# Feed-forward gate and up with tokens as rows instead of columns

## The diff under test

Gate and up are computed like the down block, with the activations stationary and the weights moving (`piece`), so tokens come out on the partitions and a chunk's 512 hidden columns along the row. Each of the two then fills one accumulator pair for a whole block instead of two pairs for half a block. ScalarE applies Silu straight from PSUM with the norm's factor `r3` as its scale. VectorE multiplies the up result in PSUM by `r3` and by the gate in one instruction for each token tile. TensorE transposes the product (eight 128 x 128 transposes a chunk, two banks), and the split into `fhi` and `flo` reads these banks. The half sums, the scaling by `rbc3`, GpSimd's product and the broadcast that made `rbc3` are dropped. The weights of gate and up are loaded in rows of 512 columns instead of 256.

```diff
@@ TensorE
+            def product_group(bank, k):
+                for m in range(2):
+                    for i in range(TT):
+                        done = nc.tensor.transpose(bank[:, m * TOK + i * P:m * TOK + (i + 1) * P],
+                                                   fprod[:, i, (2 * k + m) * P:(2 * k + m + 1) * P], ident)
+                done.then_inc(aux_ready, 1)
...
             with pe.Fori(0, LOOPS) as i:
                 g0 = 8 * Q_LOOP + 24 * i
                 for j in range(8):
                     m = j // 2
                     if j == 0:
-                        pe.wait_ge(stat_ready, G_FF + i + 1)
-                    if j in (0, 2):
-                        pe.wait_ge(ff_gate_sum, 2 * i + 3 + m)
+                        pe.wait_ge(stat_ready, G_FF + 2 * i + 2)
+                        pe.wait_ge(ff_up, i + 1)
+                    if j == 2:
+                        pe.wait_ge(ff_silu, i + 2)
...
                 for j in range(8):
-                    if j in (0, 4):
-                        pe.wait_ge(down_added, 4 * i + 3 + j // 4)
+                    if j == 0:
+                        pe.wait_ge(down_added, 4 * i + 3)
                     pe.wait_ge(lo_ready, g0 + 8 + j + 1)
-                    piece_summed(j % 4, (U_LOOP + j // 4) % 2, hboth, 4 * (j % 4))
-                for j in range(8):
-                    if j in (0, 4):
-                        pe.wait_ge(ff_up_sum, 2 * i + 3 + j // 4)
+                    piece(j % 4, j == 0, j == 7, acc[(U_LOOP + 4) % 2], h_stat, 2 * j)
+                for j in range(8):
+                    if j == 0:
+                        pe.wait_ge(down_added, 4 * i + 4)
+                    if j == 4:
+                        pe.wait_ge(ff_up, i + 2)
+                        for k in range(2):
+                            product_group(ff_bank[k], k)
                     pe.wait_ge(lo_ready, g0 + 16 + j + 1)
-                    piece_summed(j % 4, (U_LOOP + j // 4) % 2, hboth, 4 * (j % 4))
+                    piece(j % 4, j == 0, j == 7, acc[(U_LOOP + 5) % 2], h_stat, 2 * j)
...
@@ the weights' queue
                 quad(Q_LOOP + 3 * i, row_block(wdn, i * CW))
-                halved_block(Q_LOOP + 1 + 3 * i, wgu, DFF + (i + 1) * CW)
-                halved_block(Q_LOOP + 2 + 3 * i, wgu, (i + 2) * CW)
+                quad(Q_LOOP + 1 + 3 * i, column_block(wgu, DFF + (i + 1) * CW))
+                quad(Q_LOOP + 2 + 3 * i, column_block(wgu, (i + 2) * CW))
...
@@ ScalarE
-            def gate_silu(i):
-
-                if isinstance(i, int) and i == 0:
-                    act.wait_ge(ff_gate_sum, 2)
-                else:
-                    act.wait_ge(ff_out, i)
-                nc.scalar.activation(fgate[:], fgate[:], ACT.Silu).then_inc(ff_silu, 1)
+            def gate_silu(pieces, par):
+
+                act.wait_ge(piece_used, pieces)
+                for i in range(TT):
+                    done = nc.scalar.activation(fgate[:, i, :], acc[par][i], ACT.Silu, scale=r3[:, i:i + 1])
+                done.then_inc(ff_silu, 1)
 
             def ff_stat(i, buf):
 
-                act.wait_ge(ff_up, i + 1)
-                nc.scalar.activation(fhi[buf][:], fprod[:], ACT.Copy).then_inc(stat_hi, 1)
+                for k in range(2):
+                    act.wait_ge(aux_ready, use["ff", 0] + 2 * i + k)
+                    nc.scalar.activation(fhi[buf][:, 2 * k:2 * k + 2, :], aux[(use["ff", k] - 1) % 2][:], ACT.Copy).then_inc(stat_hi, 1)
...
                 for j in range(8):
                     split(q0, j)
-                    if j == 4:
-                        gate_silu(i + 1)
+                    if j == 2:
+                        act.wait_ge(ff_up, i + 1)
+                        gate_silu(8 * q0, (U_LOOP - 1) % 2)
...
                 for j in range(8):
                     split(q0 + 2, j)
-                    if j == 4:
+                    if j == 6:
                         ff_stat(i + 1, 0)
...
@@ VectorE
-            def up_times_gate(i):
-
-                dve.wait_ge(ff_up_sum, 2 * i + 2)
-                dve.wait_ge(ff_gate, i + 1)
-                nc.vector.tensor_tensor(fprod[:], fprod[:], fgate[:], ALU.mult).then_inc(ff_up, 1)
+            def up_times_gate(i, pieces, par):
+
+                dve.wait_ge(piece_used, pieces)
+                dve.wait_ge(ff_silu, i + 1)
+                if not isinstance(i, int) or i:
+                    dve.wait_ge(stat_ready, G_FF + 2 * i)
+                for t in range(TT):
+                    done = nc.vector.scalar_tensor_tensor(fprod[:, t, :], acc[par][t], r3[:, t:t + 1], fgate[:, t, :], ALU.mult, ALU.mult)
+                done.then_inc(ff_up, 1)
...
                 for j in range(8):
                     split(q0 + 2, j)
                     if j == 2:
-                        half_sum(fprod, U_LOOP + 5, 1, 8 * q0 + 16, ff_up_sum)
-                    if j == 3:
-                        up_times_gate(i + 1)
-                    if j == 5:
+                        up_times_gate(i + 1, 8 * q0 + 16, (U_LOOP + 4) % 2)
+                    if j == 7:
                         ff_stat(i + 1, 0)
-                    if j == 6:
-                        dve.wait_ge(ff_up, i + 2)
-                        half_sum(fgate, U_LOOP + 6, 0, 8 * q0 + 20, ff_gate_sum)
...
@@ GpSimd
-            with pool.Fori(0, FF_CHUNKS) as i:
-                pool.wait_ge(ff_silu, i + 1)
-                nc.gpsimd.tensor_tensor(fgate[:], fgate[:], dims(rbc3[:], [0, 4], [1, TOK]), ALU.mult).then_inc(ff_gate, 1)
```

More of the change, by code:

```diff
@@ L73 @@
 TURNED = {key: n + 1 for n, key in enumerate(TURNED_ORDER)}
-U_WOUT, U_MIX, U_WO2, U_FF, U_LOOP = 19, 44, 68, 72, 77
-U_TAIL = U_LOOP + 8 * LOOPS
+U_WOUT, U_MIX, U_WO2, U_FF, U_LOOP = 19, 44, 68, 72, 75
+U_TAIL = U_LOOP + 6 * LOOPS
 def use_of(b, half=0):
@@ L256, in build @@
         gfin = place("gfin", [P, D], at=o_r + 32768)
-        fgate = place("fgate", [P, 4, TOK], at=o_ybuf)
-        fprod = place("fprod", [P, 4, TOK], at=o_ybuf + 4096)
-        rbc3 = place("rbc3", [P, TOK], at=o_ybuf + 10240)
+        fgate = place("fgate", [P, TT, CW], at=o_ybuf)
+        fprod = place("fprod", [P, TT, CW], at=o_ybuf + 4096)
         sqj = place("sqj", [P, CW], at=o_ybuf + 8192)
@@ L341, in build @@
         h2_added, h2sq, h2var, h2rstd = sem("h2_added"), sem("h2sq"), sem("h2var"), sem("h2rstd")
-        ff_out, ff_silu, ff_gate, ff_up = sem("ff_out"), sem("ff_silu"), sem("ff_gate"), sem("ff_up")
-        ff_gate_sum, ff_up_sum = sem("ff_gate_sum"), sem("ff_up_sum")
+        ff_silu, ff_up = sem("ff_silu"), sem("ff_up")
         down_added, half_added = sem("down_added"), sem("half_added")
@@ L369, in use_taken @@
                 return h2_added, n - U_WO2 + 1
-            return ((ff_gate_sum, 2), (ff_up_sum, 1), (ff_up_sum, 2))[n - U_FF]
+            return (ff_silu, 1)
         def late(pe, q, j, transpose_group, aux_bank, aux_used):
@@ L576, in broadcast_r @@
                 done.then_inc(aux_ready, 1)
-                aux_used(name, (rbc_ready, {"rbc": 1, "rbc2": 2, "rbc3": 3}[name]))
+                aux_used(name, (rbc_ready, {"rbc": 1, "rbc2": 2}[name]))
             def x_stat(kt, i):
@@ L846, in _ @@
                         pe.wait_ge(stat_ready, G_H2 + j + 2)
[L847 to L852, removed]
+                    if c == 2 and j == 4:
+                        pe.wait_ge(ff_up, 1)
+                        for k in range(2):
+                            bank = aux_bank()
+                            product_group(bank, k)
+                            aux_used(("ff", k), (stat_ready, G_FF + k + 1))
+                    if j == 0:
+                        pe.wait_ge(*use_taken(U_FF + c - 2))
                     pe.wait_ge(lo_ready, g + 1)
-                    if c == 0:
-                        piece_turned(j, acc[n % 2], hhi, hlo)
-                    else:
-                        piece_summed(g % 4, n % 2, hboth, 4 * (j % 4))
+                    piece(g % 4, j == 0, j == 7, acc[(U_FF + c) % 2], h_stat, 2 * j)
             def f_stat(buf):
                 return lambda kt, i: (fhi[buf][:, kt, i * P:(i + 1) * P], flo[buf][:, kt, i * P:(i + 1) * P])
+            ff_bank = [aux[(use["ff", k] - 1) % 2] for k in range(2)]
             with pe.Fori(0, LOOPS) as i:
@@ L875, in _ @@
                 for j in range(8):
-                    if j in (0, 4):
-                        pe.wait_ge(down_added, 4 * i + 3 + j // 4)
+                    if j == 0:
+                        pe.wait_ge(down_added, 4 * i + 3)
                     pe.wait_ge(lo_ready, g0 + 8 + j + 1)
-                    piece_summed(j % 4, (U_LOOP + j // 4) % 2, hboth, 4 * (j % 4))
+                    piece(j % 4, j == 0, j == 7, acc[(U_LOOP + 4) % 2], h_stat, 2 * j)
                 for j in range(8):
-                    if j in (0, 4):
-                        pe.wait_ge(ff_up_sum, 2 * i + 3 + j // 4)
+                    if j == 0:
+                        pe.wait_ge(down_added, 4 * i + 4)
```

(94 more changed lines are left out.)

## The computation

```python
D_MODEL, SEQ, D_FF = 2048, 256, 5632

def swiglu(h, w_gate_up, w_down):
    gu = h @ w_gate_up                              # (256, 2048) @ (2048, 2 * 5632)
    gate, up = gu[..., :D_FF], gu[..., D_FF:]
    return (jax.nn.silu(gate) * up) @ w_down        # (256, 5632) @ (5632, 2048)

def second_block(x, ...):
    ...
        x = x + merged @ w_out[l]
        x = x + swiglu(rms_norm(x, norm_ffn[l]), w_gate_up[l], w_down[l])
    return rms_norm(x, norm_final)
```

## The kernel as it stood

| | |
|---|---|
| median of 3 runs | 1806.49 us (1806.15 to 1806.64) |
| profiled execution | 1806.06 us, span 1804.0 us |
| TensorE matmul (PE) | 1774.8 us busy, 98% of the span |
| TensorE weight load (PEld) | 1533.8 us, 85% |
| VectorE (DVE) | 1106.4 us, 61% |
| ScalarE (ACT) | 814.0 us, 45% |
| GpSimd (POOL) | 148.3 us, 8% |
| TensorE clock granted | 0.993 of full speed on average |
| weights' DMA queue | 320.31 MB, 55.0% of 16 engines' span |

### One profiled run, no edit

The page is one execution under the profiler, slowest core; times in us unless marked ns, Lnnn a source line. Parts: engine busy times, 40 slices in busy tenths (PEclk is TensorE's granted clock), DMA queues, the critical chain, the costliest instruction groups (busy, mean ns, idle before and its releaser), DMA issues.

```text
span 1804.0 us, 24698 instructions
## 1 busy us (share of the span) xinstructions
PE 1774.8 (98%) x9943; PEld 1533.8 (85%) x9943; DVE 1106.4 (61%) x1316; ACT 814.0 (45%) x1135; POOL 148.3 (8%) x156
## 2 busy tenths in 40 slices
PE   7999999999999999999999999999999999999997
PEld 7999777888798888888888898888888888888886
DVE  4545765555666467567776556666666666666666
ACT  5334566544443544444444444444444334444343
POOL 0104463000000023000000000000000000000000
PEclk8999999999999999999999999999999999999999
DMA  9554434455486545566665556555555555555552
GB/s 326 183 175 146 140 126 133 137 190 191 142 259 192 156 146 160 160 184 187 190 190 197 185 176 210 191 194 186 190 191 186 186 186 186 186 187 185 191 185 90
DMA packets 253949, 324.67 MB, mean 180 GB/s; under 512 B 6048, under 2 KB 189984, under 8 KB 253344
## 3 DMA queue, kind: packets, MB, share of 16 engines
q1 hardware_dynamic: 251616, 320.31, 55.0%
q10 hardware_dynamic: 2256, 3.28, 0.6%
HBM read 321.47 MB, written 2.10 MB: 179 GB/s over the span
## 4 chain that ended last, share of the span: by engine, by line
issue 61%; PE 32%; POOL 2%; SPq 1%; ACT 1%; DVE 1%; DMA 1%; POOLq 0%; DVEq 0%
PE acc L498 5%; PE acc L500 5%; PE acc L499 5%; PE acc L538 4%; PE acc L539 2%; PE acc L526 2%; PE acc L527 2%; PE acc L525 2%; PE aux L665 1%; DMA raw<-w_in 1%; PE scores L616 1%; PE aux L642 1%; ACT whi L1036 0%; PE acc L512 0%; PE acc L514 0%
## 5 line engine op out<-in xcount | busy, mean ns | idle before, releaser
L1405 DVE TENSOR_TENSOR wlo<-raw,whi 128x1024 fp32r<-128x1024 f32 x591 | 735.7, 1246 | 575.6 <-ACT whi L1036 574.6
L1036 ACT ACTIVATE whi<-raw 128x1024 fp32r<-128x1024 f32 x591 | 625.4, 1060 | 760.7 <-PE acc L539 448.5
L538 PE MATMUL acc<-hboth,whi 128*128 128x512 f32 x2176 | 768.9, 398 | 0.0
L539 PE MATMUL acc<-hboth,wlo 128*128 128x256 f32 x2176 | 608.7, 280 | 0.0
L538 PEld LDWEIGHTS acc<-hboth,whi 128*128 128x128 f32 x2176 | 408.7, 188 | 99.4 <-issue 1.7
L539 PEld LDWEIGHTS acc<-hboth,wlo 128*128 128x128 f32 x2176 | 410.6, 189 | 0.4
L498 PE MATMUL acc<-whi,fhi 128*128 128x512 f32 x352 | 137.3, 390 | 0.0
L500 PE MATMUL acc<-whi,flo 128*128 128x512 f32 x352 | 137.1, 390 | 0.0
L499 PE MATMUL acc<-wlo,fhi 128*128 128x512 f32 x352 | 137.0, 389 | 0.0
L525 PE MATMUL acc<-xboth,whi 128*128 128x272 f32 x320 | 93.6, 293 | 7.1 <-DVE wlo L1405 7.1
L526 PE MATMUL acc<-xboth,whi 128*128 128x272 f32 x320 | 93.6, 292 | 0.0
(11 more groups left out here) (261 smaller groups left out, 2330.9 us busy)
## 6 DMA issues: line engine op xcount, KB each, us to landing
raw<-w_in SPq DMA_DIRECT2D x115, 1024.0 KB, 5.5
raw<-w_gate_up SPq DMA_DIRECT2D x88, 1024.0 KB, 5.0
raw<-w_down SPq DMA_DIRECT2D x44, 1024.0 KB, 5.1
raw<-w_out SPq DMA_DIRECT2D x32, 1024.0 KB, 5.2
raw<-w_branch_a SPq DMA_DIRECT2D x8, 1024.0 KB, 5.7
raw<-w_branch_b SPq DMA_DIRECT2D x8, 1024.0 KB, 5.7
xres<-x SPq DMA_DIRECT2D x1, 2048.0 KB, 16.0
bias<-rel_rows ACTq DMA_DIRECT2D x2, 1024.0 KB, 9.0
```

What stands on the lines that cost most here:

```text
L538: nc.tensor.matmul(o.rearrange("p (s t) -> p s t", t=TOK), hi, both[:, :, kt, 0:TOK], start=kt == 0, stop=False)
L539: done = nc.tensor.matmul(o[:, 0:TOK], lo, both[:, 0, kt, 0:TOK], start=False, stop=kt == tiles - 1)
L1036: nc.scalar.activation(whi[:, j % 4], raw[:, j // 2, 2 * (j % 2):2 * (j % 2) + 2, :], ACT.Copy).then_inc(hi_ready, 1)
L1405: nc.vector.tensor_tensor(wlo[:, j % 4], raw[:, j // 2, 2 * (j % 2):2 * (j % 2) + 2, :], whi[:, j % 4].bitcast(F32), ALU.subtract).then_in ...
```

## Forecast, written ahead of the run

The prediction took TensorE to bound the feed-forward stretch: 1806.5 us, less 19 for gate and up pieces, plus 10 for transposes, gives 1797.5 us, between 1793.5 and 1801.5.

## On the chip

Run time went down by 0.52%.

The kernel with the change takes 1796.92 us (median; 1796.41 to 1797.51), the kernel before 1806.49 us. The ratio is 0.9948 with a 95% interval of 0.9935 to 0.996: faster by half a per cent. The prediction was 1797.5 us.

The account below looks back on a forecast made before the run.

Parts of the forecast that it names:

- TensorE sets the time in this stretch, the other engines wait for it: Feed-forward stretch: TensorE sets the time; ScalarE's 259 weight splits idled 417.2 us for matmuls, weights keep DMA only half busy.
- 0.11 us off a piece, 18 us for 168 pieces, and 1 us for the first gate block, 19 in all: Gate and up pieces: 2.83 us becomes 2.72, 18 us less over 168 pieces; first gate block about 1 us more.
- Fewer, longer matmuls are the reason: Gate and up pieces: twelve 512-column matmuls replace eight 512/256-column pairs, same columns; worth 0.11 us a piece.
- Eight transposes cost 0.89 us a chunk, 10 us in all: TensorE, product of each of 11 chunks: eight added transposes cost about 0.89 us, 10 us in all.
- The lighter VectorE and GpSimd give nothing by themselves: Dropped half sums, scaling and GpSimd's product lie off the path and give nothing by themselves.
- The new chain hides: Each chunk's Silu, product, transposes and split should hide; gate block's last split piece ready some 4 us before TensorE needs it.
- The strongest counter-case: If the chunk's new chain does not hide, TensorE waits 2 us in each of 11 chunks; kernel about 1819 us.

## Afterwards

### Why the prediction came out right, and which step was only half of it

**The main cause.** The stretch is bound by TensorE, and a piece of gate or up weights costs it 2.72 us in twelve matmuls of 512 columns, where it cost 2.83 us in eight of 512 and eight of 256. Columns are the same. About half of the saving is what each matmul costs over its columns: in rows of their own kind a 512-column matmul took 0.227 us and a 256-column one 0.120, so two short ones cost 0.013 us more than one long one, and four matmuls fewer save 0.05 us a piece. The other half is a slower rhythm that the mixed form ran in: 0.353 us for a pair of a long and a short matmul instead of 0.347. With the new form cut back to sixteen matmuls a piece the kernel took 1808.7 us instead of 1796.9, no longer faster than before. The transposes that the change needs give 10 us back: with each of them done twice the kernel took 1806.9 us. About 19 us off and 10 us on make the 9.6 us that were measured.

Point by point:

- *TensorE sets the time in this stretch, the other engines wait for it.* Held. In the kernel after, too, ScalarE's splits stood idle for matmuls, 369.4 us in all, and the profile shows no wait of TensorE for another engine in this stretch.
- *0.11 us off a piece, 18 us for 168 pieces, and 1 us for the first gate block, 19 in all.* The pieces gave 16.7 us, a little less than forecast, and the sum came out by small terms that the prediction did not have. In the loop and the tail (152 pieces) up and gate went from 2.826 to 2.723 us a piece. That is 15.7 us. The up and gate blocks ahead of the loop, 16 pieces, gave only some 0.06 us a piece, 1 us in all, since there the old form ran for the most part at 0.347 us a pair and not at the 0.354 that the prediction had read in the loop. The first gate block went from 23.89 to 22.69 us, 1.2 us. The down blocks gave 0.5 us (0.06 each in the loop), and the broadcast that is no longer needed 0.4 us. Together that is 18.8 us.
- *Fewer, longer matmuls are the reason.* Only in part as the prediction put it. With one idle transpose added in each up block of the old kernel, which takes nothing away, the pairs went from 0.353 to 0.347 us in seven of nine loop bodies and the kernel from 1806.6 to 1801.2 us. So about half of the 0.10 us a piece is a slower rhythm that the old form kept after the first down block (2.83 us a piece instead of 8 x 0.347 = 2.77), and the rest is the form: 2.77 us against 2.72. The prediction took the spacing that it read in the loop for the price of the form. That its number came out is in part luck: nearly all pieces were in that state, and no reason was given why they should be. Had they all run at the faster one, the pieces would by estimate have been worth 168 x 0.05, some 8 us, and the transposes would have eaten nearly all of the gain.
- *Eight transposes cost 0.89 us a chunk, 10 us in all.* Held: 0.88 us a chunk in the trace of after, and the kernel took 10.0 us more when they were done twice.
- *The lighter VectorE and GpSimd give nothing by themselves.* Held. With the new form cut back to sixteen matmuls a piece both were as light (VectorE 1041 us and GpSimd 121 us busy, as in the kernel after), and the kernel took 1808.7 us.
- *The new chain hides.* Held with more room than forecast: around the first chunk the gate block's last piece of weights was split 5.1 us before TensorE took it (forecast some 4), and the product's parts were there 6.6 us before the down block; TensorE waited for nobody in the whole stretch. The strongest counter-case, a wait of 2 us in each chunk and 1819 us, did not come near.

The Trainium skill ("TensorE: Matmul & The Clock Gate", Back-to-back issue gap) puts the gap between isolated matmuls at the full clock at N / 2.4 ns plus 2.5 ns. By that, four matmuls fewer would save 10 ns a piece, by estimate 2 us here (168 pieces). The matmuls of this kernel are not isolated, each has a weight load of its own, and its trace differs: 512 columns took 227 ns, 13 ns over 512 / 2.4, and the cut back to sixteen cost 67 ns a piece. The measurement decides.

### What to carry to other kernels

When TensorE never waits, count matmuls as well as columns. Compare two forms by the distance between starts in a long undisturbed run, a full piece at a time, because the records overlap and the busy share was 98% in both kernels here. A layout that lets all matmuls have the full 512 columns can pay for transposes on the same engine, but only just: here 19 us were bought for 10. Read a spacing at more than one place of the trace before taking it for the price of a form.

### What the runs showed of the hardware

In streams in which every matmul had a weight load of its own, at a granted clock of 1.00, a 512-column matmul followed the last in 0.227 us (2.72 us for twelve) and a 256-column one in 0.120 us (eight in 0.96 us).

The same sequence of matmuls (512 and 256 columns in turns, a new stationary operand for each) ran in two steady rhythms, 0.347 and 0.353 us a pair, at the same granted clock. It kept one of them for whole blocks. Blocks behind a down block began in the slower one. A single 128 x 128 transpose in between brought back the faster one in seven of nine loop bodies, and in two it did not. Pooling matmuls in between left the faster one once, and once the slower one came behind them. Doing the eight long ones first and then the eight short ones brought the kernel from 1806.6 to 1801.8 us, at 2.79 us a piece; eight pairs in turns took 2.77 us in the faster rhythm and 2.83 in the slower. Why the rhythm slips, and why the transpose failed twice, stays open. The form with tokens as rows showed no second rhythm: its triples took 0.68 us throughout the stretch, but for the first few behind each group of transposes.
